# Two blocks with sparse attention, recurrent mixing and 32 experts: order of the expert weight loads and of the last down products

**Profiler page.** The page is one execution under the profiler, slowest core; times in us unless marked ns, Lnnn a source line. Parts: engine busy times, 40 slices in busy tenths (PEclk is TensorE's granted clock), DMA queues, the critical chain, the costliest instruction groups (busy, mean ns, idle before and its releaser), DMA issues.

```text
span 1723.3 us, 17923 instructions
## 1 busy us (share of the span) xinstructions
PE 1631.4 (95%) x6932; PEld 944.1 (55%) x6932; DVE 746.9 (43%) x1517; ACT 378.9 (22%) x810; POOL 190.8 (11%) x206
## 2 busy tenths in 40 slices
PE   7999999999999999999999999998699998897986
PEld 4444454578888888855444788444233333332332
DVE  3486886465445454343774555355211121111211
ACT  4433754410000000022562223002111111110110
POOL 0000000000000000010002323050122121121211
PEclk9999999999999999999999999998799999998998
DMA  5531114030222212222121103359799999999993
GB/s 185 125 71 49 50 50 147 1 110 11 87 98 98 89 59 98 98 65 96 49 67 49 68 17 110 98 242 359 272 371 398 403 411 403 403 396 416 403 402 146
DMA packets 69090, 304.51 MB, mean 177 GB/s; under 512 B 10736, under 2 KB 11893, under 8 KB 55949
## 3 DMA queue, kind: packets, MB, share of 16 engines
q1 hardware_dynamic: 60416, 287.40, 43.1%
q0 software_dynamic: 7840, 13.80, 3.9%
q10 hardware_dynamic: 748, 2.15, 0.3%
HBM read 298.60 MB, written 15.73 MB: 182 GB/s over the span
## 4 chain that ended last, share of the span: by engine, by line
PE 82%; DMA 14%; DVE 3%; issue 1%; ACT 0%; POOL 0%; POOLq 0%; SPq 0%; DVEq 0%; ACTq 0%
DMA W<-in_w_expert_up 12%; PE ps L1153 11%; PE ps L1197 11%; PE ps L1591 9%; PE ps L1021 8%; PE ps L1294 7%; PE ps L1441 5%; PE ps L1606 5%; PE ps L1057 3%; PE ps L1017 3%; PE ps L1480 3%; PE ps L1506 2%; PE ps L1305 2%; PE ps L1076 1%; PE ps L1585 1%; PE ps L1353 1%
## 5 line engine op out<-in xcount | busy, mean ns | idle before, releaser
L2911 DVE SCALAR_TENSOR_TENSOR smb<-smb,ptb,ps 64x512 f32<-64x512 f32 x36 | 40.4, 1122 | 318.2 <-ACT smb L2046 318.2
L1591 PE MATMUL ps<-W,gb 128*64 128x512 f32 x480 | 138.2, 640 | 21.1 <-DMA W<-in_w_expert_up 16.6
L1021 PE MATMUL ps<-W 128*128 128x512 f32 (+1 forms) x336 | 149.3, 595 | 1.4 <-DVE W L2106 1.4
L1591 PE MATMUL ps<-W,ptb 128*64 128x512 f32 x464 | 131.8, 609 | 9.8 <-DMA W<-in_w_expert_up 9.2
L1294 PE MATMUL ps<-W 128*128 128x512 f32 x272 | 124.0, 606 | 1.9 <-DVE yT L2573 1.9
L1153 PE MATMUL ps<-yT,W 128*128 128x256 f32 x512 | 113.0, 379 | 0.0
L1606 PE MATMUL ps<-W,ptb 128*64 128x512 f32 x464 | 109.3, 614 | 2.4 <-DVE ptb L2917 1.5
L1197 PE MATMUL ps<-W,mix 128*128 128x256 f32 x496 | 108.5, 379 | 0.0
L1153 PEld LDWEIGHTS ps<-yT,W 128*128 128x128 f32 x512 | 97.3, 190 | 13.2
L1021 PEld LDWEIGHTS ps<-W 128*128 128x128 f32 (+1 forms) x336 | 61.2, 188 | 74.9 <-issue 72.9
L1197 PEld LDWEIGHTS ps<-W,mix 128*128 128x128 f32 x496 | 94.2, 190 | 12.8
(11 more groups left out here) (456 smaller groups left out, 2405.5 us busy)
## 6 DMA issues: line engine op xcount, KB each, us to landing
W<-in_w_expert_up SPq DMA_DIRECT2D x25, 2048.0 KB, 36.8
W<-in_w_expert_down SPq DMA_DIRECT2D x25, 2048.0 KB, 33.6
W<-in_w_expert_gate SPq DMA_DIRECT2D x24, 2048.0 KB, 37.5
W<-in_w_in SPq DMA_DIRECT2D x16, 2048.0 KB, 7.7
W<-in_w_up SPq DMA_DIRECT2D x8, 2048.0 KB, 8.1
W<-in_w_down SPq DMA_DIRECT2D x8, 2048.0 KB, 8.0
W<-in_w_out SPq DMA_DIRECT2D x4, 2048.0 KB, 7.9
yT<-in_w_expert_gate SPq DMA_DIRECT2D x3, 2048.0 KB
```

The lines of the kernel that those rows point to most:

```text
L1021: ins = pe.matmul(ps[0:n, bank, :], wv[:, k, j * P:j * P + n], hT[:, k, :], start=(k == 0), stop=(k == KT - 1))
L1591: ins = pe.matmul(ps[64 * part:64 * part + 64, 2, :], xsT[s][:, k, :], w[part][:, k, :], start=(k == 0), stop=(k == KT - 1))
L2911: dve.scalar_tensor_tensor(out=hid.rearrange("r (k p) -> r p k", k=4), in0=sgate.rearrange("r (p k) -> r p k", k=4), scalar=slot_weight[:, ...
```

**Starting point.**

- time, median of 3: 1724.87 us (1723.23 to 1727.7)
- the profiled execution: 1725.09 us, span 1723.3 us
- granted TensorE clock, mean: 0.977 of full speed
- PE busy: 1631.4 us (95%)
- PEld / DVE / ACT / POOL busy: 55% / 43% / 22% / 11%
- DMA, mean over the span: 177 GB/s, in the experts about 400 GB/s
- chain that ended last: PE 82%, DMA 14%, DVE 3%, issue 1%

**Reference program.**

```python
h = rmsnorm_2(x, norm2_g)
g_idx = argmax(h @ w_rg + b_rg)                 # one of 4 groups
top_v, top_i = top_k(e_logits_of_group, 2)      # two of its 8 experts
top_w = softmax(top_v) * p_group
# for each expert, on its tokens xs:
y = (silu(xs @ w_gate[e]) * (xs @ w_up[e])) @ w_down[e]     # 1024 -> 512 -> 1024
x = x + sum over the two experts of top_w * y
```

**Modification.** The three loads of expert 0 are issued between the two halves of the branch weights instead of behind the output weights. The load of piece 8 is issued behind the four output stores instead of ahead of the last one. From piece 13 on, the loads are issued in another order: for each expert q from 1 on, down of expert q + 3 and gate of expert q + 4 (both wait for the gate and up product of q), then up of expert q + 3 (which waits for the down product of q - 1). The lagged order of down products holds to the last block, whose own down product then follows; ScalarE's order follows that of TensorE.

```diff
+            # (names, source, fixed: moved up here, unchanged)
             for half in range(2):
                 c = C_MERGE + 4 + half
                 sp.wait_ge(*chunk_done[c - 2])
...
                 sp.dma_start(wm, io["w_branch_mlstm_2"][0][:, cols].rearrange("(k p) c -> p k c", p=P)
                              ).then_inc(branch_load, 16)
+                if half == 0:
+                    sp.wait_ge(turn_evac, turned_by(T_BR, NT - 1))
+                    fixed(0)
+                    sp.wait_ge(gate_read, 28)
+                    fixed(1)
+                    fixed(2)
             for half in range(2):
                 load(C_WO2 + half, cols_of(io["w_out_2"][0], 512 * half, 512))
-            sp.wait_ge(turn_evac, turned_by(T_BR, NT - 1))
-            fixed(0)
-            sp.wait_ge(gate_read, 28)
-            fixed(1)
-            fixed(2)
...
             for i in range(NT):
-                if i == NT - 1:
-                    sp.wait_ge(y_done, 18 + 2 * WO.index("M6"))
-                    fixed(8)
                 sp.wait_ge(x_ready, WO_FINAL[i])
                 sp.dma_start(out[0, i * P:(i + 1) * P, :], x[:, i, :]).then_inc(out_store, 16)
+            sp.wait_ge(y_done, 18 + 2 * WO.index("M6"))
+            fixed(8)
...
-            for m in range(SPLIT[-1] + 1, 3 * NE):
+            up_next = [m for q in range(1, NE - N_PIECES // 3) for m in (3 * q + N_PIECES, 3 * q + N_PIECES + 1, 3 * q + N_PIECES - 1)]
+            up_next = [m for m in up_next if m < 3 * NE]
+            up_next[-2:] = sorted(up_next[-2:])
+            for m in up_next:
                 q, j = divmod(m, 3)
+                if q in HALVED and j == 0:
+                    continue
                 sp.wait_ge(*given_up(m))
                 if q not in HALVED or j == 2:
                     sp.dma_start(weights(m), source[j][which]).then_inc(piece_load[m % N_PIECES], 16)
-                elif j == 0:
-                    sp.wait_ge(*given_up(m + 1))
+                else:
+                    sp.wait_ge(*given_up(m - 1))
                     for half in range(2):
                         for g in range(2):
-                            half_of(m + g, which, half).then_inc(half_load[q][half], 16)
+                            half_of(m - 1 + g, which, half).then_inc(half_load[q][half], 16)
...
# TensorE, in the loop over the blocks
                 turn_tokens(1 - s)
-                if 1 < n <= AT_ONCE:
+                if n > 1:
                     block_down(n - 1)
                 turn_rows(n)
-                if n == 0 or n >= AT_ONCE:
+                if n == 0 or n == STATIC - 1:
                     block_down(n)
...
# ScalarE
-                if n <= AT_ONCE:
+                if n < STATIC:
                     hidden_silu(n + 1)
...
-                if AT_ONCE < n < STATIC:
-                    hidden_silu(n + 1)
```

More of the change, by code:

```diff
@@ L73 @@
 HALVED = (NE - 2, NE - 1)
-AT_ONCE = STATIC - 3
 QA, KA, VA, QI, KI, WI, QD, KD, VD = 0, 512, 1024, 1536, 2048, 2112, 2120, 2632, 3144
@@ L665, in _, with fixed @@
                     load(C_MERGE + 2 * half + br_, cols_of(w2, MG + D * br_ + 512 * half, 512))
+            names = ("w_expert_gate_2", "w_expert_up_2", "w_expert_down_2")
+            source = [io[nm_].rearrange("l e (p k) n -> (l e) p k n", p=P) for nm_ in names]
+            def fixed(m):
+                sp.dma_start(weights(m), source[m % 3][m // 3]).then_inc(piece_load[m], 16)
             for half in range(2):
@@ L726, in half_of @@
                 return sp.dma_start(weights(m)[:, ks, :], source[m % 3][which][:, ks, :])
-            which = expert_at(FIXED)
+            first_expert = expert_at(FIXED)
             for half in range(2):
@@ L731, in _ @@
                 for m in SPLIT:
-                    half_of(m, which if m // 3 == FIXED else m // 3, half).then_inc(piece_load[m % N_PIECES], 16)
-            for m in range(SPLIT[-1] + 1, 3 * NE):
-                q, j = divmod(m, 3)
-                if j == 0:
-                    which = expert_at(q)
+                    half_of(m, first_expert if m // 3 == FIXED else m // 3, half).then_inc(piece_load[m % N_PIECES], 16)
+            up_next = [m for q in range(1, NE - N_PIECES // 3) for m in (3 * q + N_PIECES, 3 * q + N_PIECES + 1, 3 * q + N_PIECES - 1)]
+            up_next = [m for m in up_next if m < 3 * NE]
+            up_next[-2:] = sorted(up_next[-2:])
+            assert sorted(up_next) == list(range(SPLIT[-1] + 1, 3 * NE))
+            known = {}
+            for m in up_next:
+                q, j = divmod(m, 3)
+                if q not in known and q > FIXED:
+                    known[q] = expert_at(q)
+                which = known[q] if q > FIXED else first_expert if q == FIXED else q
+                if q in HALVED and j == 0:
+                    continue
                 sp.wait_ge(*given_up(m))
@@ L925, in _ @@
                     fetch(n + 5, (n + 5) % 2, n + 4)
-                elif n == STATIC - 3:
-                    fetch(STATIC + 1, 0, STATIC + 1)
+            fetch(STATIC + 1, 0, STATIC + 1)
             base = nth[0]
```

**Forecast.** The prediction took the DMA engines to bound the experts, the end following the stream of pieces. Its terms, -1 + 1.5 + 5 - 5 = +0.5 us, gave 1725.4 us, with a range of 1718 to 1732.

**After the run.** Run time stayed within half a per cent, up by 0.27%.

The changed kernel takes 1729.43 us (median of 6; 1728.37 to 1730.64), the kernel before 1723.32 us on the same occasion. The ratio is 1.0027, with an interval of 1.0016 to 1.0038: slower by 3 to 6.5 us. The profiled execution took 1728.37 us, its span 1726.5 us.

A forecast was written before the change was run, and what follows sets the result against it.

The forecast's parts named there:

- all four of its terms: Early load -1 us, later stream start +1.5, later landing of up of expert 29 +5, lag -5.
- The experts are bound by the DMA engines, and the end follows the stream.: Expert stretch: DMA engines busy throughout at 406 GB/s from 1400 to 1500 us; a 2 MB piece takes about 5.2 us.
- The early load is worth at most 1 us.: Loading expert 0 early takes 6 MB out of a stretch with DMA only 0.55 busy; 1 us gain allowed.
- The stream starts 1.5 us later, and from there on the engines stay busy in both orders.: At up of expert 4, queue idles some 7 us longer, two later gaps close for 5.5 us; no throughput change afterwards.
- The last DMA wait is for up of expert 29, one piece (5 us) later.: At PE's last DMA wait, down of expert 29 goes ahead of its up, which lands about 5 us after 1667.4.
- The lag gives about 5 us back.: Around blocks 33 and 34, filling the gap from 1690.96 to 1693.89, smaller ones and the slower down product saves about 5 us.
- The rival it named: At the end, lag saves only 2.9 us, up weights land 5 and 1.5 us later: about 1731 us; slower-by-over-0.3% chance 0.20.

**Why the prediction was right in its range and wrong in its parts.**

The prediction was 1725.4 us, no change that can be told, from 1718 to 1732. The kernel came out at 1729.4 us, slower by 0.27% (0.16 to 0.38%). The range held; the sum, +0.5 us, was short: all four of its terms were mis-sized, and that their errors went against each other in part, and so kept the time within the range, is luck.

The main cause of the slower time is the new issue order: with the old order put back and all else kept, the kernel took 1.0001 of the time before (0.9989 to 1.0012), with the new order 1.0027. With only the last 14 pieces back in the old order it was still 1.0017 (1.0007 to 1.0028): the larger part of the loss seems to come from the stream as a whole, which lands about 3 us later, and the smaller from the place of up at the end, though the intervals overlap. The other two parts of the change go against each other. The early moves alone (expert 0 loaded early, and down of expert 2, piece 8, behind the output stores) gave 0.9978. The lag alone (down products one block behind up to the last block) gave 1.0014. Without the lag the order costs more: 0.9978 with the early moves alone, 1.0041 (1.0024 to 1.0057) with the new order on top, that is 9 us by the medians and 11 us by the ratios. With the lag the end without the new order is already later, so less is left for the order to cost.

- *The experts are bound by the DMA engines, and the end follows the stream.* Right: 409 GB/s from 1400 to 1500 us in the changed kernel, and with the old order put back, and with the early moves or the lag alone, the chain ended through the last weights' landing. In the changed kernel itself it ends through PE, which runs on from the product of block 32 without another wait for a load.
- *The early load is worth at most 1 us.* Wrong: the early moves alone made the kernel 0.22% faster, 3.9 us by the medians. The prediction costed expert 0's load, and there the trace shows an empty queue instead (2 GB/s from 1150 to 1160 us). It left out the other move, the load of piece 8 behind the last output store. That store now lands sooner, and the loads of up and gate of expert 3, which wait for it, go out at 1193.5 us; they went out at 1203.3 us before, just ahead of the first gather of tokens at 1207.5. That gather took 9.06 us before and takes 3.59 us now. The two loads run beside the last store of the tokens to be gathered instead (`h_scratch`): it now takes 14.36 us, where none took over 9.5 us before, and the gather starts 1.4 us later for it. The rows of the kernel before (the queue's, then the chain's), and then of the changed one:

```profile
1203.25 0.34 SPq L685 DMA_DIRECT2D W<-in_w_expert_up  x1
...
1207.49 9.06 DMA stage<-h_scratch,idcol
1218.95 8.93 PE ps L1591 x32
```

```profile
1193.50 14.36 DMA h_scratch<-stage
1208.88 3.59 DMA stage<-h_scratch,idcol
```

  Block 0's product starts at 1214.9 us, 4.1 us sooner; 1.5 us of that was there before the change acts, in a load of the branch weights ahead of the moved ones (issued at 1056.0 against 1057.6 us). The Trainium skill says in "DMA: Bandwidth & Descriptors", section "Issuing engines are not separate DMA queues", that DMAs started by different engines run on the same 16 DMA engines and interleave. By that rule a gather from GpSimd's queue is lengthened by SyncE's loads in flight, and the trace agrees: 9.06 us beside them, 3.59 us without. That the move of piece 8 and not that of expert 0 is what gains is read from the traces (in the kernel before too, the DMA engines were not full from 1160 to 1170 us, 0.90 and 0.86 busy, so little of expert 0's load was left by then); no run took the two apart.
- *The stream starts 1.5 us later, and from there on the engines stay busy in both orders.* Right in kind, too small. The new order leaves DMA at 0.34 from 1230 to 1240 us (0.97 with the old order put back) and short of work again behind 1610 us (0.79, against 1.01). With the new order kept for all but the last 14 pieces the last expert's first half was waited for until 1695.0 us, with the old order throughout until 1692.1 us: the stream loses about 3 us in these two executions.
- *The last DMA wait is for up of expert 29, one piece (5 us) later.* This step failed: the wait taken was the wrong one. For expert 28, one block earlier, both down of 28 and gate of 29 go ahead of up, two pieces; only for expert 29 is it one, since gate of 30 is issued later, in halves. PE's last wait became that of block 32. With the old order put back up of expert 28 landed at 1648.5 us, in the changed kernel at 1659.9 us: 11.4 us between them, the stream's own loss included, where the prediction had 5.
- *The lag gives about 5 us back.* Wrong where the last weights set the end. The gap of 2.9 us ahead of the down product of block 34 holds only 1.5 us of idle time; for the rest PE runs small products that the lag does not remove. In the kernel before (idle time in brackets):

```profile
1692.76 0.62 PE L1599 MATMUL ps<-ident,smb 64*128 64x64 f32 x5 [1.00 <-DVE smb L2911]
1693.89 5.25 PE L1606 MATMUL ps<-W,ptb 128*64 128x512 f32 x16 [0.52 <-DVE ptb L2917]
```

  And what PE saves there it then stands waiting for the last expert's weights: with the lag alone their last half came at 1700.7 us, after 1.2 us of idle time. The lag takes one down product out of that wait and puts it behind the last gate and up product, so that 22 us follow that product in place of 17. The lag alone made the kernel before slower by 0.14% (0.05 to 0.23%). With the new order PE runs without a wait for a load from block 32 to the end, and there the traces have it 3.1 us shorter with the lag (66.6 us from that product to the end, 69.7 without). In the times the gain is not clear of the noise: 1.0027 (1.0016 to 1.0038) with the lag, 1.0041 (1.0024 to 1.0057) without.
- The rival it named, an end at about 1731 us by late up weights with a lag that saves too little, is near in its number, and the up weights were late; but no second late expert stands behind the last wait, and the lag and the early moves were mis-sized in it as in the sum.

**What to carry to other kernels.**

In a stream bound by DMA the order of issue moves the landing of each piece, even if no byte is added: here two pieces put ahead of the one that was needed first, with the stream's own loss, made it land 11.4 us later. An order that holds a load back until two others have gone can also leave the queue short of work, and that loss stays until the end (3 us here). The end there is the later of two chains, the compute behind the last wait and the landing of the last piece with what stands behind it; a gap that is filled on the first can lengthen the second, so the tail is priced from the last landing on, too. And look at what a store or a load holds back behind it in the queue: here the gain is read, in the traces, at a load moved behind a store that others wait for, not at the three loads moved into idle time.

**What the runs showed of the hardware that was not expected.**

A wait in front of a product can cost twice: after 3.7 us without work PE's product of block 32 took 8.78 us in place of 7.02, with the granted clock at 0.83 in that stretch of the changed kernel, from the higher of its two levels (2.4 GHz) to the lower (1.2 GHz) for part of it.

```profile
1660.00:1670.00 10.00, 10.00 (x44) 4.02 (x46) 0.65 (x1) 0.59 (x1) 0.18 (x1) 0.83 0.99 402
```

Here that 1.8 us is on the path, since no DMA wait follows it any more. Not each wait costs it: with the lag alone the product of the same block took 7.09 us after 2.98 us without work, while with the old order put back the product of block 33 took 8.78 us after 1.85 us.
